# A mixture-of-experts layer on one core: units in the experts' own order, and another order of work in the last unit

**Trace summary.** The page is one execution under the profiler, slowest core; times in us unless marked ns, Lnnn a source line. Parts: engine busy times, 40 slices in busy tenths (PEclk is TensorE's granted clock), DMA queues, the critical chain, the costliest instruction groups (busy, mean ns, idle before and its releaser), DMA issues.

```text
span 1066.0 us, 14902 instructions
## 1 busy us (share of the span) xinstructions
PE 970.0 (91%) x5095; PEld 781.3 (73%) x5096; DVE 639.9 (60%) x1010; ACT 452.4 (42%) x673; POOL 253.1 (24%) x306
## 2 busy tenths in 40 slices
PE   4899999999998899999749999999999999999981
PEld 3598777789997677776637788777777777787861
DVE  5523177774336656665767865666758577665554
ACT  5321344442224132222315745656556475654450
POOL 2200000000000001000026524545435364532233
PEclk9899999999999999999659999999999999999996
DMA  7332111112034521216538977797979888887383
GB/s 266 88 86 63 39 40 40 41 50 80 31 110 144 202 99 60 79 60 237 178 121 311 321 237 236 235 314 211 301 244 299 286 262 261 272 288 216 103 267 147
DMA packets 86256, 184.55 MB, mean 173 GB/s; under 512 B 8339, under 2 KB 29024, under 8 KB 86210
## 3 DMA queue, kind: packets, MB, share of 16 engines
q1 hardware_dynamic: 76114, 153.55, 41.7%
q0 software_dynamic: 9952, 29.86, 11.0%
q10 hardware_dynamic: 144, 0.52, 0.2%
HBM read 151.93 MB, written 31.42 MB: 172 GB/s over the span
## 4 chain that ended last, share of the span: by engine, by line
PE 70%; DVE 14%; issue 7%; ACT 5%; POOL 2%; DMA 0%; DVEq 0%; ACTq 0%; POOLq 0%
PE PS L1671 18%; PE PS L1673 17%; PE PS L1672 17%; PE PS L1831 4%; PE PS L1943 2%; DVE WL L1456 2%; ACT WH L1014 2%; PE PS L1919 1%; DVE HL L1573 1%; DVE WP L558 1%; DVE HB L1581 1%; PE PS L1846 1%; PE PS L1902 1%; DVE XL L1568 1%; PE PS L1803 1%
## 5 line engine op out<-in xcount | busy, mean ns | idle before, releaser
L1456 DVE TENSOR_TENSOR WL<-RAW,WH 128x2048 fp32r<-128x2048 f32 x94 | 213.9, 2289 | 103.8 <-ACT WH L1014 102.6
L1014 ACT ACTIVATE WH<-RAW 128x2048 fp32r<-128x2048 f32 x96 | 184.1, 1918 | 12.4 <-PE PS L1673 10.9
L1671 PE MATMUL PS<-WH,XH 128*128 128x512 f32 x400 | 166.3, 416 | 13.3 <-issue 7.1
L1673 PE MATMUL PS<-WH,XL 128*128 128x512 f32 x400 | 158.4, 396 | 0.0
L1672 PE MATMUL PS<-WL,XH 128*128 128x512 f32 x400 | 157.8, 395 | 0.0
L1671 PEld LDWEIGHTS PS<-WH,XH 128*128 128x128 f32 x400 | 76.2, 191 | 34.8 <-issue 21.6
L765 POOL TENSOR_TENSOR dst<-dst,stat 128x4 f32<-128x4 f32 x8 | 8.1, 1014 | 351.6 <-DVE dst L1408 351.6
L1671 PE MATMUL PS<-WH,HH 128*128 128x512 f32 x200 | 79.8, 399 | 10.9 <-DVE HL L1573 10.9
L776 POOL TENSOR_TENSOR stat<-stat 128x1 f32<-128x1 f32 x93 | 58.6, 634 | 127.4 <-ACT YB L1068 107.5
L1673 PEld LDWEIGHTS PS<-WH,XL 128*128 128x128 f32 x400 | 76.2, 191 | 17.2
L1672 PEld LDWEIGHTS PS<-WL,XH 128*128 128x128 f32 x400 | 76.5, 191 | 13.5
(11 more groups left out here) (351 smaller groups left out, 1849.9 us busy)
## 6 DMA issues: line engine op xcount, KB each, us to landing
RAW<-in_w_gate_dram SPq DMA_DIRECT2D x32, 1024.0 KB, 8.5
RAW<-in_w_up_dram SPq DMA_DIRECT2D x32, 1024.0 KB, 11.6
RAW<-in_w_down_dram SPq DMA_DIRECT2D x32, 1024.0 KB, 5.0
wraw<-in_w_in_dram SPq DMA_DIRECT2D x22, 512.0 KB, 4.6
XT<-in_x_dram SPq DMA_DIRECT2D x8, 512.0 KB, 9.4
vo_dram<-vo SPq DMA_DIRECT2D x16, 256.0 KB, 2.1
wout<-in_w_out_dram SPq DMA_DIRECT2D x4, 1024.0 KB, 7.8
VM<-vo_dram SPq DMA_DIRECT2D x16, 256.0 KB, 6.1
```

The source lines that it names most:

```text
L1014: A(WH[:, d % SPLITS, :], RAW[:, j, :], ACT.Copy).then_inc(s_whi, 1)
L1456: V.tensor_tensor(WLS[d % SPLITS][:, :], RAW[:, TURN[d][1] if d else 0, :], WH[:, d % SPLITS, :].bitcast(fp32), ALU.subtract).then_inc(s_w ...
L1671: mm(bank, ah, bh, start=start, stop=False)
L1673: return mm(bank, al, bh, start=False, stop=stop)
```

**Timings so far.**

| quantity | value |
|---|---|
| median of 3 runs | 1065.23 us (1063.89 to 1067.74) |
| profiled execution, its own time | 1067.88 us |
| its span | 1066.0 us |
| TensorE (PE) busy | 970.0 us (91%), 5095 instructions |
| weight loads of TensorE (PEld) busy | 781.3 us (73%) |
| VectorE (DVE) busy | 639.9 us (60%) |
| ScalarE (ACT) busy | 452.4 us (42%) |
| GpSimd (POOL) busy | 253.1 us (24%) |
| DMA | 184.55 MB, 173 GB/s in the mean |
| mean granted TensorE clock | 0.96 |

**Computes.**

```python
def hier_moe(x, w_grp, b_grp, w_er, b_er, w_gate, w_up, w_down):
    """Top-1 expert group, then top-2 experts inside that group; SwiGLU experts."""
    b_, s, dm = x.shape                                   # 1, 1024, 1024
    xt = x.reshape(b_ * s, dm)
    grp_logits = (xt @ w_grp + b_grp).astype(jnp.float32)                 # 4 groups
    grp_prob = jax.nn.softmax(grp_logits, axis=-1)
    g_idx = jnp.argmax(grp_logits, axis=-1)
    p_g = jnp.take_along_axis(grp_prob, g_idx[:, None], axis=-1)
    e_logits = (xt @ w_er + b_er).astype(jnp.float32).reshape(-1, N_GROUPS, EXPERTS_PER_GROUP)
    sel = jnp.take_along_axis(e_logits, g_idx[:, None, None], axis=1)[:, 0]
    top_v, top_i = lax.top_k(sel, TOP_K_INNER)
    gate = p_g * jax.nn.softmax(top_v, axis=-1)
    e_idx = g_idx[:, None] * EXPERTS_PER_GROUP + top_i
    combine = jnp.sum(jax.nn.one_hot(e_idx, N_EXPERTS, dtype=jnp.float32) * gate[..., None], axis=1)
    out = jnp.zeros_like(xt)
    for e in range(N_EXPERTS):                            # 16 experts, F = 512
        y = (jax.nn.silu(xt @ w_gate[e]) * (xt @ w_up[e])) @ w_down[e]
        out = out + combine[:, e:e + 1] * y
    return out.reshape(b_, s, dm)

def reference(x, ...):
    for l in range(DEPTH):                                # DEPTH = 1
        ...                 # RMSNorm, input projection, conv, mLSTM heads, window attention
        x = x + jnp.concatenate([hm, ha], axis=-1) @ w_out[l]
        x = x + hier_moe(rmsnorm(x, norm_ffn[l]), w_grp[l], b_grp[l], w_er[l], b_er[l],
                         w_gate[l], w_up[l], w_down[l])
    return rmsnorm(x, norm_final)
```

**Patch.** The second table and its chain (`order_values`, `order_keys`, `order_places`, `ordered_table`, with their products on TensorE) are removed, and every engine reads `tab`; a place past the last unit gets the column `COLS` in it. On VectorE the low parts of the last two row groups of unit 0 come after `scatter_rows` and piece 2. In the last unit, ScalarE makes piece 6 after two squares instead of before them, VectorE makes piece 5 before the gated products, and the last unit's own rows are added before the tiles 6 and 7 are scaled. The wait for the last stores is SyncE's instead of GpSimd's. `TURN` gives for each piece number the weight piece and whether it belongs to the next unit.

```diff
             sp.wait_ge(s_wlo, 1)
             load_piece(0, sp.value_load(tab[0:1, 1:2], min_val=0, max_val=NE - 1))
             sp.wait_ge(s_cmb, 1)
-            sp.wait_ge(s_tab, 2)
             sp.dma_start(comb_dram.rearrange("(t p e) o -> p t (e o)", p=P, e=NE), comb[:, :, :]).then_inc(s_cmbst, 16)
...
-                    e1 = sp.value_load(tab2[0:1, bass.ds(u + 1, 1)], min_val=0, max_val=NE - 1)
-                    e2 = sp.value_load(tab2[0:1, bass.ds(u + 2, 1)], min_val=0, max_val=NE - 1)
+                    e1 = sp.value_load(tab[0:1, bass.ds(u + 1, 1)], min_val=0, max_val=NE - 1)
+                    e2 = sp.value_load(tab[0:1, bass.ds(u + 2, 1)], min_val=0, max_val=NE - 1)
...
-            e1 = sp.value_load(tab2[0:1, bass.ds(n_loop + 1, 1)], min_val=0, max_val=NE - 1)
+            e1 = sp.value_load(tab[0:1, bass.ds(n_loop + 1, 1)], min_val=0, max_val=NE - 1)
...
@@ -726,6 +721,8 @@
                 sp.dma_start(out2d[i * P:(i + 1) * P, :], tile_of(i)).then_inc((s_out0, s_out1)[i % 2], 16)
             sp.wait_ge(s_out0, 16 * NT // 2)
             sp.wait_ge(s_out1, 16 * NT // 2)
+            sp.wait_ge(s_sca, 32 * n_loop + 96)
+            nc.sync.sem_inc(s_f4, 1)
...
             pool.wait_ge(s_tab, 1)
-            gather(1, 1, 1, tab)
+            gather(1, 1, 1)
             gather_half(1, idxcs[1], 1)
             pool.wait_ge(s_ids, 1)
-            pool.wait_ge(s_tab, 2)
             pool.wait_ge(s_cmbst, 16)
             gather_gates(gix)
             pool.dma_start(nfin, bcast(norm_final, D)).then_inc(s_nfin, 16)
@@ -822,7 +818,7 @@
...
                 nc.gpsimd.indirect_dma_start(
                     out2d, bass.IndirectOffsetOnAxis(ap=idsc[:, hf:hf + 1], axis=0), rows_[:, hf, :], None,
                     bounds_check=S - 1, oob_is_err=False).then_inc(s_sca, 16)
-            pool.wait_ge(s_sca, 32 * n_loop + 96)
-            settle(50)
...
             hi_piece(u, 5)
-            hi_piece(u, 6)
             for i in range(NT):
                 if i == 2:
+                    hi_piece(u, 6)
                     hidden_hi(u, 0, 1)
                     hidden_hi(u, 1, 0)
                 act.wait_ge(s_vm[i], 32)
...
+            V.tensor_scalar(idle_[:, :], C("u"), counts[:, 3 * NU:], float(COLS), ALU.is_ge, ALU.mult)
             link(V.scalar_tensor_tensor(kk_[:, :], counts[:, 2 * NU:3 * NU], -1.0, C("u"), ALU.mult, ALU.add))
             link(V.scalar_tensor_tensor(kk_[:, :], tab[:, 0:NU], 4.0, kk_[:, :], ALU.mult, ALU.add))
-            V.tensor_scalar(tab[:, 2 * NU:3 * NU], kk_[:, :], 2.0, float(COLS - 2), ALU.mult, ALU.min).then_inc(s_tab, 1)
-
-            q, rank_, a_, b_, key, fixed, pos_ = (um[:, i:i + w] for i, w in
-                                                  ((0, 4), (4, 1), (5, 1), (6, 1), (7, 1), (8, 1), (9, 1)))
-            expert_, second_, column_ = (uv[:, i:i + 1] for i in range(3))
-            number = C("tokid", NU)[:, 0:1]
-
-            def order_values():
-
-                dve.wait_ge(s_cnt, 4)
-                link(V.tensor_copy(q, PS[0:NU, 4, 0:4]))
-                V.tensor_copy(second_, q[:, 1:2]).then_inc(s_uni, 1)
-                link(V.tensor_scalar(expert_, q[:, 0:1], float(NE - 1), None, ALU.min))
...
-                dve.wait_ge(s_cnt, 5)
-                dve.wait_ge(s_uni, 3)
-                link(V.tensor_copy(rank_, PS[0:NU, 4, 4:5]))
-                V.scalar_tensor_tensor(a_, rank_, -1.0, number, ALU.mult, ALU.add)
...
-                link(V.tensor_tensor(key, key, fixed, ALU.add))
-                V.tensor_scalar(uw[:, :], C("ident", NU)[:, 0:NU], key, None, ALU.mult).then_inc(s_uni, 1)
...
-            def order_places():
-
-                dve.wait_ge(s_cnt, 6)
-                link(V.tensor_scalar(ur[:, 0, :], PS[0:NU, 4, 8:8 + NU], key, None, ALU.is_lt))
...
-            def ordered_table():
-
-                dve.wait_ge(s_cnt, 7)
...
-                V.tensor_copy(tab2[:, 3 * NU:], tab[:, 3 * NU:])
-                V.tensor_scalar(tab2[:, 2 * NU:3 * NU], PS[:, 5, 2 * NU:3 * NU], 2.0, None,
-                                ALU.mult).then_inc(s_tab, 1)
-
-            order_values()
+            link(V.tensor_tensor(kk_[:, :], kk_[:, :], idle_[:, :], ALU.add))
+            V.tensor_scalar(tab[:, 2 * NU:3 * NU], kk_[:, :], 2.0, float(COLS), ALU.mult, ALU.min).then_inc(s_tab, 1)
+
             lo_piece(0, 0)
-            order_keys()
...
             x_lo(0, 0, 0)
             x_lo(0, 1, 0)
-            order_places()
             lo_piece(0, 1)
-            x_lo(0, 2, 0)
-            x_lo(0, 3, 0)
-            ordered_table()
             scatter_rows()
             dve.wait_ge(s_ids, 1)
             dve.wait_ge(s_cmbst, 16)
             lo_piece(0, 2)
+            x_lo(0, 2, 0)
+            x_lo(0, 3, 0)
             lo_piece(0, 3)
...
                 dve.wait_ge(s_th, 2 * u + n + 1)
                 V.scalar_tensor_tensor(HB[:, hf, :], SG[:, hf, :], 1.0, PS[:, 2 * hf, :],
                                        ALU.add, ALU.mult).then_inc(s_sil, 1)
+            last_lo_piece(u, 5)
...
             for hf, bank in ((1, 3), (0, 1)):
                 V.scalar_tensor_tensor(HB[:, hf, :], HB[:, hf, :], gt[:, hf:hf + 1], PS[:, bank, :],
                                        ALU.mult, ALU.mult).then_inc(s_hb, 1)
-            last_lo_piece(u, 5)
             hidden_lo(u, 0, 1)
             hidden_lo(u, 1, 0)
             last_lo_piece(u, 6)
...
-            dve.wait_ge(s_nfin, 16)
-            variance(0)
-            for c in range(NT):
-                if c + 1 < NT:
-                    variance(c + 1)
-                scale(c, tile_of(c))
-
-            dve.wait_ge(s_gath[0], 16 * n_loop + 64)
...
+            def last_rows(n, hf):
                 if hf:
...
                 V.scalar_tensor_tensor(row, y, 0.5, row, ALU.mult, ALU.add).then_inc(s_fz, 1)
+
+            dve.wait_ge(s_nfin, 16)
+            variance(0)
+            for c in range(NT):
+                if c == 6:
+                    dve.wait_ge(s_gath[0], 16 * n_loop + 64)
+                    last_rows(0, 1)
+                    last_rows(1, 0)
+                if c + 1 < NT:
+                    variance(c + 1)
+                scale(c, tile_of(c))
...
-            for i in range(3):
-                mm(PS[0:NU, 4, i:i + 1], acu[:, NU * i:NU * i + NU], ones[0:NE, 0:1], start=True, stop=True)
-            mm(PS[0:NU, 4, 3:4], ones[0:NE, 0:NU], acu[:, 3 * NU:], start=True, stop=True).then_inc(s_cnt, 1)
-            pe.wait_ge(s_uni, 3)
-            mm(PS[0:NU, 4, 4:5], C("tri", NU)[:, 0:NU], uv[:, 1:2], start=True, stop=True).then_inc(s_cnt, 1)
...
-                    if j == 2:
-                        pe.wait_ge(s_xl, 4 * u + 4)
                     pe.wait_ge(s_wlo, 6 * u + j + 1)
                     with pe.If(second > 0):
                         gate_up(par, j, j, 1)
                     gate_up(par, j, j, 0).then_inc(s_wused, 1)
                     if j == 1:
+                        pe.wait_ge(s_xl, 4 * u + 4)
                         pe.wait_ge(s_gath[1 - par], 16 * u + 48)
                     x_group(j - 1, 1 - par)
...
-            pe.wait_ge(s_uni, 4)
-            mm(PS[0:NU, 4, 8:8 + NU], ones[0:NU, 0:NU], uw[:, :], start=True, stop=True).then_inc(s_cnt, 1)
             pe.wait_ge(s_gath[0], 32)
             x_group(0, 0)
             x_group(1, 0)
...
-            with pe.If(has_second(0, tab) > 0):
+            with pe.If(has_second(0) > 0):
                 gate_up(0, 0, 0, 1)
             gate_up(0, 0, 0, 0).then_inc(s_wused, 1)
-            pe.wait_ge(s_uni, 5)
-            mm(PS[:, 5, 0:3 * NU], ones[0:NU, :], ur[:, :, :].rearrange("p a b -> p (a b)"),
-               start=True, stop=True).then_inc(s_cnt, 1)
             x_group(2, 0)
             x_group(3, 0)
-            pe.wait_ge(s_tab, 2)
...
```

More of the change, by code:

```diff
@@ L157, in build @@
         cst_at = 0
-        tab2 = at("tab2", cst_at + 4 * (CONST["sel"][0] + 3 * (COLS + 8)), [P, 3 * NU + 1], i32)
         idx, ids, gix = (at(n, cst_at + 4 * (CONST["sel"][0] + (COLS + 8) * i), [P, COLS + 2], i32)
@@ L297, in build @@
         kk_ = tbuf("kk_", [P, NU])
[L298 to L301, removed]
+        idle_ = tbuf("idle_", [P, NU])
         assert t_at[0] <= hn_at + 28 * KB
@@ L786, in scatter_half, with column, gather @@
                     compute_op=ALU.add).then_inc(s_sca, 16)
-            def column(u, tab=tab2):
+            def column(u):
                 return pool.value_load(tab[0:1, bass.ds(u + 2 * NU, 1)], min_val=0, max_val=COLS)
-            def gather(u, n, par, tab=tab2):
-                nc.gpsimd.tensor_copy(idxcs[par][:, :], idx[:, bass.ds(column(u, tab), 2)]).then_inc(s_idxc, 1)
+            def gather(u, n, par):
+                nc.gpsimd.tensor_copy(idxcs[par][:, :], idx[:, bass.ds(column(u), 2)]).then_inc(s_idxc, 1)
                 pool.wait_ge(s_idxc, n)
@@ L823, in unit @@
                     gather(u + 2, 3 * u + 2, par)
```

(34 more changed lines are left out.)

**Outcome.** Faster: a run takes 1.0% less time than it did.

| quantity | before | after |
|---|---|---|
| median of 4 runs, us | 1066.33 (1063.89 to 1067.74) | 1054.86 (1054.19 to 1056.51) |
| ratio to before, 95% interval | | 0.9898 (0.9877 to 0.9918) |
| span of the profiled execution, us | 1066.0 | 1052.4 |
| TensorE busy, us | 970.0 (91%) | 966.1 (92%) |
| VectorE busy, us | 639.9 | 637.0 |

The kernel is 11.5 us faster by the medians; the two profiled executions differ by 13.6 us. The engines do nearly the same work, so the time came mostly out of waits, and these sit in two places: the entry of the expert stage and the end of the kernel.

The account below looks back on a forecast made before the run. TensorE was taken to bound the expert stage, busy nearly throughout from 600 us on. From 1065.2 us, entry -6, end -3, order +4 and a possible one-block last unit +1 gave 1061 us, with 1052 to 1070 in 8 of 10.

Parts of the forecast that it names:

- the gain at the entry: Start of the expert stage, without the ordering chain: 5 us, plus 1 us for the second unit, so -6 us.
- the gain at the end: Last unit and last stores: squares off the path, wait moved, rows' squares before two scalings; together -3 us.
- a loss of 5 us from the order of the units: Plain order of units: +4 us for about two more one-block pairs, +1 us weighted for a one-block last unit.
- the earlier first transposes: Entry: the first row transposes start when the gather lands, not behind the ordering chain, an estimated 2.5 us sooner.
- the wait for the ordered table: Entry: TensorE waits for the ordered table during most of the 2.54 us before 559.68.
- earlier weight loads: Entry: weight loads no longer wait for the ordered table; 1 us counted for the second unit, whose loads start sooner.
- the squares: Last unit: two squares of 1.04 us leave the path to the last hidden rows, part of the -3 us.
- The wait for the last stores: End of the kernel: the 2.40 us wait for the last store moves to another queue, part of the -3 us.
- one-block units beside each other: Order of units: neighbours of one block cost some 2 us more each than with a two-block unit between.
- the loss of 2.6 us in 24 us at the start: Units 0 and 1, seemingly one-block: TensorE busy 21.4 of 24 us from 576 to 600 us, basis of the neighbour cost.
- four of them together: Slower case: four or more adjacent one-block units lose almost 4 us each, +15; with a one-block last unit, 1076 us.
- A one-block unit at the very end: Last unit: with one block, result loads and stores stick out, some +5 us; about one chance in three, weighted +1.

**Why the prediction missed.**

The prediction was 1061 us, 4 us faster; measured were 1054.9 us, 11.5 us faster, inside the range of 1052 to 1070 us. The direction was right and the size was not: the gain at the entry was put at 6 us and measured 9.8, the gain at the end was put at 3 and measured 5, and a loss of 5 us from the order of the units was expected that didn't come.

**The main cause: TensorE no longer stops ahead of the loop over the units.** The prediction gave the removal of the ordering chain 6 us: 2.5 for the earlier first transposes, 2.5 for the wait for the ordered table, and 1 for earlier weight loads. The first hidden rows came 9.8 us sooner (565.14 instead of 574.92). With everything else of the change in place, and only TensorE held until the time at which the table used to be ready, the kernel took 1064.7 instead of 1054.9 us (7.5 us more by the two ratios to the kernel before, as the runs were made beside different ones), and in its trace the first hidden rows came 10.2 us later. So the whole gain of the entry is TensorE's stop. The first transposes came 2.2 us sooner (541.74 instead of 543.92), close to the 2.5 counted. Two terms of the stop's price were missing:

- The first is what stands behind the release. Before the change the ordered table was made at 557.14 us, and the first product started at 559.67; in the held kernel the release came at 557.37 us and the first product at 559.80. The prediction read these 2.5 us as the wait for the table, but they lie behind it, and the wait came on top: TensorE stood still for 4.34 us. Without a stop both vanish: in the changed kernel the first product of the loop starts at 552.33 us, right behind the transposes. What TensorE does in the 2.5 us isn't in the profile; the loop's register loads and branches, done while products still run where nothing stops it, are a likely reason, not a shown one. The first product in the loop came 7.3 us sooner, where 5 were counted.
- The second is the clock, which the prediction put at nothing. Before the change TensorE's granted clock was 1.00 ahead of the pause of 4.34 us; behind it, at 0.50, the twelve products stood 0.43 us apart, and only the next ones 0.23: 12 x 0.20 = 2.4 us. When the held kernel was given 20 products that nobody reads, to fill the hold, those twelve ran at 0.23 us, and 1.7 us of the time (1.4 us of the span) came back though the loop began 1.05 us later. By the Trainium skill, TensorE: Matmul & The Clock Gate, "What's actually happening", the array's clock is gated to half of 2.4 GHz or left at full rate according to how busy TensorE has been; the two paces in this trace agree with the two levels.

Earlier weight loads, gates and transposes gave nothing by themselves: the held kernel had them all, and its first hidden rows came at 575.3 us, against 574.9 before the change.

**The end: counted 3 us, measured 5.** With the changes of the last unit and the last wait alone, in the kernel before, the time was 1062.96 against 1068.2 us. Two parts make it. The path from the last gate and up product over the high part of piece 6 to the last hidden rows became 2.3 us shorter. The prediction counted the squares with 1.04 us, the length of their piece in the chain; ScalarE was at both squares and the reads of their sums from 1027.98 to 1030.26 us, which is these 2.3 us. The wait for the last stores and the small operation behind it, 2.40 + 0.23 us, left GpSimd's end: given back alone they took the stretch from the last issue to the end of the span from 8.2 to 10.8 us. GpSimd waits there for its last store to land. By the Trainium skill, DMA: Bandwidth & Descriptors, "Anatomy of one DMA", a transfer issued by GpSimd has about 2.0 us of fixed cost, most of it the receipt of the write. This trace doesn't show the receipt as the larger part of the wait: the DMA engines still moved data from 1055.6 to about 1057.2 us, and the wait ended at 1057.62. Adding the rows between the tiles gave almost nothing: from the low part of piece 6 to the first store of these rows it was 17.7 us before (1034.35 to 1052.02) and 18.1 us after (1023.44 to 1041.53), because GpSimd then waited for the store of the last tile instead, and to the end of the last issue it was 20.9 and 20.8 us.

**The order: counted +5 us, measured about none.** The prediction held that one-block units beside each other cost 2 us more each. With the old order put back in the changed kernel by constants alone, the stretch from the first to the last hidden rows was 454.0 us, against 454.2 us in the plain order. The number of such pairs was foreseen rightly, three instead of one; their price was not. The step that failed: the loss of 2.6 us in 24 us at the start was read as the price of having a one-block neighbour, and a one-block unit between two-block units was taken to lose almost nothing. The trace says otherwise. A two-block unit takes 35.9 us in a run of its like; 72 products fewer, at 0.228 us each, should make 19.5 us. In a run of one-block units each takes 23.0 us, 3.5 lost. A lone one between two-block units lengthens the three intervals that it touches by 3.3 us beyond that sum (94.6 us, from 775.30 to 869.89, against 3 x 35.9 - 16.4), and in the old alternation it was 3.1 us (58.5 us for a unit of each kind, against 55.4). The loss goes with the unit and hardly with its neighbours, and neither order removed it. The plain order did put four of them together, as the prediction feared, and it cost almost nothing.

A one-block unit at the very end, which the prediction weighted with 1 us, didn't occur: the last unit had two blocks in both orders, and this case wasn't tried.

A rest stays. The entry and the end make 14.8 us, and the two profiled executions differ by 13.6: between the first and the last hidden rows the change should have saved the 2.3 us of the end and saved 1.1 (455.3 against 454.2 us). The order explains 0.2 us of the rest; the cause of the other 1.0 us stays open.

**What to carry to other kernels.**

A stop of TensorE can cost more than its wait: here 2.5 us passed between release and first product, and the products at half clock behind it cost 2.4 us. Both can be read in the timeline, from the end of the instruction that releases TensorE and from the distance of the products' starts. Before an order of jobs is made on the chip, compare a job's loss in a run of its like with that of a lone one; if they are equal, as they nearly were here (3.5 and 3.3 us), the order is worth nothing, and the chain that makes it stands in front of the first unit. Filling a pause with products that nobody reads can pay only where TensorE is on the path behind it: in the last unit of the kernel before it made TensorE finish 1.4 us sooner and the span no shorter.

**What the hardware showed.**

A pause of TensorE did not alone decide whether the clock fell. Behind 2.79 us of idle time, after 20 filling products, all twelve products stayed at 0.23 us; behind 2.45 us, after 8 of them, the first six were fast and the next six slow, so the clock fell while TensorE was busy again. What decides it stays open. In the last unit a pause of 3.54 us before the change was followed by eight products at 0.43 us, and one of 1.27 us after it by none.

The span ends a nearly fixed time after GpSimd's work: 8.2 us after the end of its last issue where it waits for nothing, 10.8 us where the wait and the small operation of 2.6 us follow.
